# First chunk of a decoder layer's input projection: all four weight slabs, then the second chunk

### Which function is being tuned?

```python
def rms_norm(x, g):
    y = x * lax.rsqrt(jnp.mean(x * x, axis=-1, keepdims=True) + EPS)
    return y * g

h = rms_norm(x, attn_norm_g[l])                 # x: 4 x 4096 x 2048
proj = h @ w_in[l]                              # 2048 x 4096
q, k, v, p = jnp.split(proj, [1024, 2048, 3072], axis=-1)
q = rms_norm(heads(q), q_norm_g[l])             # 8 heads of 128
k = rms_norm(heads(k), k_norm_g[l])
a = moba_attention(q, k, heads(v), rel_bias)    # block-sparse attention
m = multiscale_pool(p, pool_w[l], pool_scale[l])
x = x + jnp.concatenate([a, m], axis=-1) @ w_out[l]
x = x + conv_ffn(rms_norm(x, ffn_norm_g[l]), w_up[l], conv_w[l], conv_b[l], w_down[l])
```

### What does the change do?

The order of visits becomes chunk by chunk: chunk 0 on slabs 0, 1, 2, 3, then chunk 1, and so on. The loads of x tiles 2 and 3 move from behind the scaling of tiles 0 and 1 to behind unit 8, and SyncE waits ahead of them for all of slab 2. The load of slab 2 no longer waits for x tile 3; that of slab 3 does. The squares, roots and scaling of chunks 1 and 2 get other places in the list. The strip's steps go from units 8 to 127 to units 17 to 126. TensorE begins the first key unit part by part as `hn` comes, and begins a value unit quarter by quarter as its slab comes.

```diff
-        visits = [(0, 0), (0, 1), (1, 0), (1, 1), (0, 2), (0, 3), (1, 2), (1, 3)]
-        for c in range(2, 8):
-            visits += [(c, sl) for sl in range(4)]
+        visits = [(c, sl) for c in range(8) for sl in range(4)]
...
-        plan_norm(1, ((2, 2, 3, 3), (4, 4, 5, 5)), (4, 6), ((4, 4, 5, 5), (6, 6, 7, 7)))
-        plan_norm(2, (range(18, 22), range(22, 26)), (23, 27), ((24, 25, 26, 26), (28, 28, 29, 30)))
+
+        after(8, ("x", 2))
+        after(8, ("x", 3))
+        plan_norm(1, ((11, 11, 12, 12), (13, 13, 14, 14)), (13, 15), ((13, 13, 14, 14), (15, 15, 15, 15)))
+        plan_norm(2, ((20, 20, 21, 21), (23, 23, 24, 24)), (24, 27), ((25, 25, 26, 26), (28, 28, 29, 30)))
...
-            steps += [("hn", a, p) for p in range(4)] + [("x", 2 + a)]
-        steps += [("w", 1), ("cp", 0), ("w", 2), ("w", 3)]
+            steps += [("hn", a, p) for p in range(4)]
+        steps += [("w", 1), ("w", 2), ("cp", 0), ("w", 3)]
...
         for j in range(40):
-            after(8 + 3 * j, ("bl", j))
-            after(10 + 3 * j, ("bs", j))
+            after(17 + 11 * j // 4, ("bl", j))
+            after(19 + 11 * j // 4, ("bs", j))
...
                     if i >= 2:
                         sp.wait_ge(s_hn, 4 * (i - 1))
+                    if i == 2:
+                        for a in range(4):
+                            sp.wait_ge(d_w[8 + a], 16)
...
                     if x == 0:
                         pool.wait_ge(d_x[7], 16)
-                    elif x == 2:
+                    elif x == 3:
                         pool.wait_ge(d_x[7], 32)
...
                         _, _, kq, c, sl, n = st
-                        pe.wait_ge(s_hn, 8 * (c + 1))
+                        if kq:
+                            pe.wait_ge(s_hn, 8 * (c + 1))
                         pe.wait_ge(d_w[4 * sl + n], 16)
                         hn = hn_of(c)
                         for dc in range(16):
+                            if kq == 0 and dc % 4 == 0:
+
+                                pe.wait_ge(s_hn, 5 + dc // 4)
                             ins = pe.matmul(ps[bank][:], W[sl][:, n, dc, :], hn[:, dc, :], start=(dc == 0), stop=(dc == 15))
...
                         _, _, c, si, n, vn, _ = st
                         pe.wait_ge(s_hn, 8 * (c + 1))
-                        for a in range(4):
-                            pe.wait_ge(d_w[4 * (2 + si) + a], 16)
                         hn = hn_of(c)
                         for dc in range(16):
+                            if dc % 4 == 0:
+                                pe.wait_ge(d_w[4 * (2 + si) + dc // 4], 16)
                             ins = pe.matmul(ps[bank][:], hn[:, dc, 128 * n:128 * n + 128], Wv[si][:, dc, :],
```

### What does the profiler show before the change?

How to read it: one execution, slowest core, us unless ns; L and a number is a source line. 1 busy time by engine, 2 the same in 40 slices (tenths; PEclk the granted TensorE clock), 3 DMA queues, 4 the chain that set the end, 5 groups by cost and what they waited for, 6 DMA issues and landing times.

```text
span 3350.3 us, 55092 instructions; the slowest of 8 cores (3326.9 to 3350.3 us)
## 1 busy us (share of the span) xinstructions
PE 3144.9 (94%) x20157; PEld 1810.0 (54%) x20347; DVE 1394.2 (42%) x2185; ACT 1311.9 (39%) x2150; POOL 267.8 (8%) x427
## 2 busy tenths in 40 slices
PE   5899998998777779999999999999999999999999
PEld 2344443444555556656666666444466666665444
DVE  4354642534878873444444444200044444442000
ACT  4335341344778762225444444100044444441000
POOL 1123220000000003320000000000000000000000
PEclk8999999999999999999999999999999999999999
DMA  9453437021765525544444446566443444354664
GB/s 191 122 165 112 138 104 135 33 72 41 235 175 167 174 80 184 167 151 74 75 75 75 76 76 109 139 139 136 106 74 75 75 75 75 74 108 98 134 134 91
DMA packets 124085, 380.01 MB, mean 113 GB/s; under 512 B 15408, under 2 KB 65968, under 8 KB 105392
## 3 DMA queue, kind: packets, MB, share of 16 engines
q0 software_dynamic: 29792, 185.22, 29.5%
q1 hardware_dynamic: 94032, 191.26, 18.0%
HBM read 473.06 MB, written 67.51 MB: 161 GB/s over the span
## 4 chain that ended last, share of the span: by engine, by line
PE 81%; DVE 6%; DMA 5%; issue 3%; ACT 3%; SPq 1%; DVEq 0%; ACTq 0%; POOL 0%; POOLq 0%
PE pp L1422 36%; PE pp L1435 17%; PE pp L1399 6%; PE pp L531 5%; PE pp L523 5%; PE pp L555 3%; PE pp L545 3%; DMA raw<-strip 3%; PE pp L1057 2%; ACT PT L1101 2%; DVE PT L1135 1%; PE pp L1039 1%; DVE PT L1149 1%; DMA wub<-w_up 1%; DMA kT_s<-stg 1%
## 5 line engine op out<-in xcount | busy, mean ns | idle before, releaser
L1422 PE MATMUL pp<-H,wub 128*128 128x343 bf16 x8448 | 1241.1, 310 | 9.6 <-DMA wub<-w_up 7.5
L1422 PEld LDWEIGHTS pp<-H,wub 128*128 128x128 bf16 x8448 | 825.4, 98 | 425.1 <-issue 10.8
L1475 ACT ACTIVATE uy<-pp 128x343 f32<-128x343 f32 x528 | 241.4, 457 | 954.7 <-PE pp L1422 937.2
L1435 PE MATMUL pp<-gT,wdb 128*128 128x512 bf16 x2758 | 604.9, 379 | 6.2 <-DVE rt L1538 3.1
L1525 DVE SCALAR_TENSOR_TENSOR uy<-uy,sb_cw,uy 128x1024 f32<-128x1024 f32 x176 | 226.0, 1284 | 659.0 <-ACT uy L1477 659.0
L1435 PEld LDWEIGHTS pp<-gT,wdb 128*128 128x128 bf16 x2816 | 275.4, 98 | 335.4 <-issue 3.6
L1101 ACT ACTIVATE PT<-pp,sb_bias 128x1024 bf16<-128x1024 f32 (+1 forms) x320 | 315.3, 1053 | 77.8 <-PE pp L1039 77.0
L1477 ACT ACTIVATE uy<-pp,sb_cb,sb_cw 128x343 f32<-128x343 f32 x528 | 334.0, 633 | 0.0
L1057 PE MATMUL pp<-vh,PT 128*128 128x129 bf16 x2368 | 196.1, 223 | 87.4 <-DVE PT L1149 48.5
L1538 DVE TENSOR_TENSOR rt<-pp,rt 128x512 f32<-128x512 f32 x64 | 44.2, 691 | 558.0 <-PE pp L1435 534.7
L1057 PEld LDWEIGHTS pp<-vh,PT 128*128 128x128 bf16 x2368 | 152.0, 99 | 187.4 <-issue 162.7
(11 more groups left out here) (118 smaller groups left out, 2439.1 us busy)
## 6 DMA issues: line engine op xcount, KB each, us to landing
wub<-w_up POOLq DMA_DIRECT2D x88, 1024.0 KB, 8.7
wdb<-w_down POOLq DMA_DIRECT2D x32, 1408.0 KB, 11.9
xr<-xT SPq DMA_DIRECT2D x64, 512.0 KB, 8.8
xt<-xto SPq DMA_DIRECT2D x48, 343.0 KB, 3.8
x_s<-x1r POOLq DMA_DIRECT2D x24, 686.0 KB, 5.4
rt<-x_s SPq DMA_DIRECT2D x32, 514.5 KB, 4.1
out<-rt SPq DMA_DIRECT2D x32, 512.0 KB, 11.9
mrow<-mk_s SPq DMA_DIRECT2D x8, 1920.0 KB, 7.5
```

The lines of the kernel that those rows point to most:

```text
L1422: ins = pe.matmul(ps[b][:, 0:CH], wub[x % 2][:, gv, dc, :], H[:, dc, CH * c:CH * c + CH], start=(dc == 0), stop=(dc == 15))
L1435: ins = pe.matmul(ps[6 + v % 2][:], wdb[y % 2][:, j, :], gT[:, j, 512 * c:512 * c + 512], start=(j == 0), stop=(j == NJ - 1))
L1475: act.activation(out=ub[i][gv][:, CH * c:CH * c + CH], in_=ps[b][:, 0:CH], func=AF.Copy).then_inc(s_ue, 1)
```

### How fast was the old version?

| what | value |
|---|---|
| time, median of 3 runs | 3350.98 us (3350.29 to 3761.38) |
| the profiled execution, its own time | 3351.33 us |
| its span on the slowest core, core 0 | 3350.3 us |
| spans of the 8 cores | 3326.9 to 3350.3 us |
| PE busy | 3144.9 us (94%) |
| DVE busy | 1394.2 us (42%) |
| ACT busy | 1311.9 us (39%) |
| POOL busy | 267.8 us (8%) |
| chain that ended last, share of PE | 81% |
| chain, share of DMA | 5% |
| window 0 to 20 us: PE busy, DMA share | 6.10 us, 0.79 |
| window 20 to 40 us | 11.88 us, 1.00 |
| window 40 to 60 us | 15.19 us, 1.02 |
| window 60 to 80 us | 10.48 us, 0.81 |
| window 80 to 100 us | 16.46 us, 1.02 |
| window 100 to 120 us | 11.85 us, 0.67 |
| window 120 to 140 us | 19.95 us, 0.19 |

### What was predicted before the run?

Transfers of x and four weight slabs bound the first 125 us, TensorE what follows. Third chunk at 113 + 57.5 + 2 = 172.5 us, not 181.71, 9 us earlier: 3351 - 9 = 3342 us; range 3330 to 3353 us, 8 in 10.

### Did it help?

Change in run time: +0.54%.

| | before | after |
|---|---|---|
| median of 6 runs | 3356.94 us | 3375.12 us |
| fastest run | 3350.29 us | 3366.53 us |
| ratio to the kernel before | | 1.0054, 95% interval 1.0038 to 1.0070 |
| the profiled execution, own time | 3351.33 us | 3374.65 us |
| its span on the slowest core | 3350.3 us (core 0) | 3373.6 us (core 5) |

The change made the kernel slower, by 0.54%, about 18 us. The ratio leaves disturbed runs out.

What follows compares the result with a forecast made beforehand.

Steps and rivals of the forecast that it cites:

- Bound by the transfers, not by TensorE: First 125 us: transfers of x and the four weight slabs set the pace, about 14 us a slab, 7.08 us first x tile.
- x tiles 2 and 3 by 77 us, slab 3 by about 92 us: Load landings after slabs 0 to 2, which land by about 62 us; unit 12 then ends near 93.5 us.
- The norm behind unit 15: Last squares' sums, root and 16 scaling operations of x tile 3 follow unit 15, ending 104 us; second chunk starts near 113 us.
- Its 16 units run without a break: Second chunk: units without waits take 57.5 us, plus 2 us for a lowered clock; third chunk starts at 172.5 us.
- TensorE bounds what follows: From the third chunk on, TensorE sets the pace, so its 9 us earlier start should reach the end.
- The way to the other side: Strongest slower case: slab 3 alone and late scaling each stretch 10 us; third chunk near 192 us, time about 3361 us.
- the late scaling: Scaling of x tile 3 behind unit 15, ahead of the second chunk; stretches by 10 us in the slower case.

### Why was the prediction wrong: the hand-overs were priced as if the transfers followed each other without a gap?

The forecast was 9 us faster, 3342 us, with at most 3353 us; the kernel took 3375.12 us, 18 us more than before.

**The main cause.** The change lets slab 3 be issued only when x tile 3 has landed, and x tiles 2 and 3 only behind slab 2 and unit 8. With the one wait of slab 3 taken away, and nothing else, the ratio to the kernel before fell from 1.0054 to 0.9995, which is the whole loss.

**"Bound by the transfers, not by TensorE", in the first 125 us: right while slabs 0 to 2 land.** The forecast took 14 us a slab out of the DMA view. Slab 2 landed at 63.2 us on the mean of the cores, where 62 us was forecast, and unit 8 started at 56.9 us, 25.3 us ahead of the kernel before. For the first x tile it took 7.08 us from a row of the chain of waits. That row is only the landing of the tile's first quarter, at 8.14 us on core 0; the whole tile landed at 12.75 us. The size was right by luck: a tile has 2.1 MB, and at the 296 GB/s that the DMA engines moved from 75 to 87 us in the changed kernel, 4.2 MB take 14 us.

**The failed step: "x tiles 2 and 3 by 77 us, slab 3 by about 92 us".** The sum took 15 us for both x tiles and 15 us for slab 3, as if each began when the one before had ended. Measured were 85.0 and 101.2 us. On the slowest core slab 2 had landed at 64.1 us, the first load of x was issued at 68.83 us, the last piece of x landed at 86.9 us, slab 3 was issued from 87.44 us and landed at 104.2 us. Between 65 and 69 us the DMA share was 0.02, and from 87 to 104 us, with slab 3 alone, 0.85 to 0.89. Unit 12 waited 17.28 us for its first quarter. With the wait of slab 3 for x tile 3 taken away alone, slab 3 landed at 77.9 us, the second chunk started 21.4 us earlier, and the ratio was 0.9995 (0.9971 to 1.0020). The same bytes, x tiles 2 and 3 and slab 3, then took 27.6 us behind slab 2, near the forecast's 30 us, against 38.0 us with the wait. So the size of the transfers was right, and the gaps between them were the term left out. That the bytes alone were the limit is ruled out by the same run: x tile 3 landed only 6.2 us later with all of slab 3 let in ahead of it.

The Trainium skill says in "DMA: Bandwidth & Descriptors", section "Issuing engines are not separate DMA queues", that transfers from different engines run on the same 16 DMA engines and interleave. The run without the wait agrees: the last quarters of slab 3 and x tile 2 were in flight together on a DMA share of 1.00 to 1.05.

**The norm behind unit 15: seen, but too small by 2.3 us.** The forecast gave 19.5 us from the end of unit 12 to the second chunk; it was 21.8 us (104.1 to 125.9 us), with a matmul group for the squares, about 1 us, between the units. With that norm moved to where slab 3 was loading, and the load of x tile 4 held until slab 3 had landed, units 13 to 15 took 11.5 us instead of 21.8 us, the second chunk started at 111.3 us, and the ratio was 1.0010 (0.9975 to 1.0045). So the late norm is a second large loss, which stands apart from the hand-overs. The forecast had counted this step without asking whether it could lie in the idle time.

**"Its 16 units run without a break": wrong by 7.8 us.** The forecast took 57.5 us from the rows of the kernel before, plus 2 us for the clock; measured were 67.3 us. The rows of before come from a plan with one part of squares behind one unit. The diff puts two behind one, and GpSimd, which adds three times 0.67 us and the gaps between for each part, makes TensorE wait four times, 4.7 us in all, the longest 1.80 and 2.16 us; and the 16 matmuls behind the wait of 1.80 us took 5.30 us instead of 3.62 us. With the old places put back alone the 16 units took 59.6 us, which is the forecast's own 59.5 us, and the ratio was 1.0035 (1.0023 to 1.0047).

The three misses are 10.6 us at unit 12, 2.3 us in the norm and 7.8 us in the second chunk, 20.7 us together: 172.5 us forecast for the third chunk, 193.2 us measured. A fourth is not in the size but in the reference. The forecast set its 172.5 us against 181.71 us of core 0; the mean of the cores before was 178.7 us.

**"TensorE bounds what follows": right from unit 48 on.** The loss was 14.5 us at the third chunk, 17.0 us at unit 48 and 16.8 us at the end. The 2.5 us between are units 32 to 47, which took 60.4 us instead of 57.9 us; the cause is open.

**The way to the other side was named, and given too little room.** It put the third chunk at 192 us, and 193.2 us came, which is luck in part. It named two stretches of 10 us each: slab 3 alone behind x cost 10.6 us more than forecast, but the late scaling only 2.3 us. The other 7.8 us came from the places of the third chunk's norm, which it did not see. Its time, 3361 us, lay outside the range given and was 10 us above the kernel before, where 18 us were measured; 3 us of the rest are the reference just named, and 2.5 us the units 32 to 47.

With slab 3 let go and the third chunk's norm put back, both at once, the kernel took 0.9963 (0.9947 to 0.9980) of the time before. So the rest of the change gains about 12 us, and the change as it stands lost that gain and 18 us more, by one wait and by the places of the norms in the plan. How much of the 12 us is the order chunk by chunk itself was not tried.

### What carries over to other kernels?

When a diff replaces transfers that overlap by transfers that wait for each other, price each hand-over: last landing, the releasing engine's other work ahead of the issue, the issue itself, the first landing; here x landed 8 us and slab 3 9 us later than the sum of the transfers gave, and without the one wait the same bytes took 10.4 us less. If a transfer is the limit, ask in which windows the DMA share would fall below 1, and put the work that needs no transfer into the wait. Rows of the kernel before price a stretch only if the diff leaves the order inside it alone.

### What did the runs show of the hardware?

- Slab loads, which cast from float32 to bfloat16, wrote 126 to 128 GB/s alone on the engines at a share of 0.85 to 0.89; x tiles without a cast, with a store of values beside them, moved 296 GB/s at 0.90. A slab is 2.1 MB as written and twice that as read, so its read rate was about 252 to 256 GB/s, an estimate from these sizes. Here a slab took the DMA engines 14 us, as long as two x tiles, which have the same float32 bytes.
- TensorE was granted 0.50 of its clock, the level of 1.2 GHz, from 87 to 104 us, having had no matmul between about 76 and 93 us; a group of four matmuls took 1.87 us there and 1.02 us at 60.79 us, at a granted clock of 1.00. After the 8.01 us wait the granted clock was 0.50 from 130 to 134 us, and the first 32 matmuls took 9.04 us against 7.10 us without a wait ahead of them. The Trainium skill tells of this in "TensorE: Matmul & The Clock Gate", section "HAM oscillation — how this bites in real kernels": TensorE drops to the lower clock while it waits for a DMA, and the next tile starts slow. The trace agrees: TensorE waited 17.28 us for slab 3 and was granted 0.50 behind it.
- A wait of only 1.80 us for GpSimd was followed by 16 matmuls in 5.30 us instead of 3.62 us, at a granted clock of 0.68: nearly as much again as the wait. The length of the wait alone does not decide it: on the same core 48 matmuls behind a wait of 2.42 us took 10.52 us and 80 behind one of 2.16 us took 17.43 us, the full pace in both. What decides it is open.
